# Two SSM input units as split fp32r products, and what moves with them in a one-chip decoder block

## The chip, the cores and the metric

The kernel runs on all 8 cores of one Trainium2 chip. Each core owns 64 of the 512 positions and repeats the work on earlier positions that it needs, so no core waits for another. The time is the device time, in microseconds (us), of the slowest core; one value is the median of several runs.

A core has five engines with queues of their own. TensorE (PE in the profile; PEld is its weight load) multiplies matrices, VectorE is DVE, ScalarE is ACT, GpSimd is POOL, and SyncE (SP) here only issues transfers. An engine works through its own list in order; semaphores order the engines against one another.

## The reference, cut to what matters

A hybrid decoder block: differential attention and a diagonal state-space model (SSM) run side by side, are merged by gates, and an MLP follows. The change touches the SSM's input `u`, the SSM's tables, and the order of the first heads.

```python
proj = rmsnorm(x, g_mix) @ w_in                       # 512 x 1024 times 1024 x 5632
q, k, v, u, gate_a, gate_s = split(proj)              # u: 512 x 512
lb = exp((a_re + 1j * a_im) * exp(log_dt))            # 32 groups x 64 states
bu = einsum('blgh,gph->blgp', u.reshape(b, l, 32, 16), bb)
s = scan(s_t = lb * s_{t-1} + bu_t)                   # over the positions
y = (s.re @ c_re - s.im @ c_im) + d * u
ssm = glu(gelu(y) @ w_glu)
attn = rmsnorm(softmax_1(q, k) @ v - lam * softmax_2(q, k) @ v)
x = x + (sigmoid(gate_a) * attn + sigmoid(gate_s) * ssm) @ w_out
out = rmsnorm(x + relu(rmsnorm(x) @ w1) ** 2 @ w2)
```

All data are float32.

## The kernel before

**Units.** All weights come as 124 "units" of 128 x 1024 floats (512 KB), in the order of their use. Units 0 to 11 are the SSM input (units 0, 3, 6, 9, which the code numbers 0 to 3 in `U_UNIT`) and the queries (the other eight). From unit 12 on, three units make a head: its keys (`K_UNIT`) and two units of gates. From unit 36 on come the "late" units: GLU, values, output projection, MLP. Units before 36 go into a ring of 8 slots, `raw`; a late unit goes into a place listed in `LATE_ORDER`, which is memory that something else has left. SyncE issues all of it from one list written out by hand: `load_unit` waits for the slot's last reader, or for the semaphore that frees the place, so a wait there holds all loads behind it.

**SSM input.** `u_unit` (L1241) multiplies two 128-row blocks of the normalized input `hT` with one unit. Positions are in four tiles of 128. Three are full (L1253, 512 columns in fp32; the trace has two records for each fp32 matmul). The fourth is made of the core's own 64 positions and the first 64 as two half-width matmuls (L1256). ScalarE copies the four tiles to SBUF (`copy_u`).

**Tables.** The SSM state moves by powers of lambda. VectorE builds `lam_t` (128 powers, both parts) by doubling: `grow_tables(l)` makes 2n columns from n with four products, a difference and a sum, and squares the power for the next level (`square_powers`). The same function also doubles `E1`, the "frame", the unit-modulus part of the powers for the core's own 64 positions, in levels 0 to 5: six more instructions a level. TensorE turns `lam_t` (`turn_lam(0)`, then `turn_lam(1)`), ScalarE copies it (`copy_lam`), and `drive` (L1371) multiplies it with `u`. VectorE weighs the result by windows (`read_drive`, L1017). `own_drive` (L1384) needs VectorE to have read the drive from PSUM.

**Heads.** For each head TensorE computes keys (L1309), turns the weights of the head before (`turn_w`, L1334), runs two gate units (L1278) and the scores (L1322). VectorE adds the bias and takes the maximum (`pre`), ScalarE takes the exponential, VectorE scales (`post`). GpSimd masks the bias (L489). The bias of a head is read from DRAM, where ScalarE's queue has written a skewed row (`frow`, at unit 8 in its list); SyncE waits for that write ahead of `load_bias(0)`, at unit 14 in its list. SSM steps fill the places between the heads; the end of an earlier one frees memory for late units.

**Split products.** Further on, attention times the input (`z_tile`) is already computed as three fp32r products, high x high, high x low and low x high (`mm3`, L1221 to L1223), with ScalarE rounding the high part and VectorE or GpSimd subtracting to get the low one.

```python
def mm3(dst, a_hi, a_lo, b_hi, b_lo, start, stop):
    MM(dst, a_hi, b_hi, start=start, stop=False)
    MM(dst, a_hi, b_lo, start=False, stop=False)
    return MM(dst, a_lo, b_hi, start=False, stop=stop)
```

Of the kernel before, what the change touches and what calls it, by code (L numbers as in the profile page):

```python
# [26 lines left out]
P = 128  # L27
# [24 lines left out]
U_SLOT = 12  # L52
# [49 lines left out]
def build(nc, x, units, ssm_rates, ssm_bc, cols_of, sub_gain, lambdas, rel_bias, onehot, key_mask, g_final, out):  # L102
# [73 lines left out]
    def late_places(name, places, offset):  # L176
# [9 lines left out]
    xh_p = [xh[:, 2 * (j % 2):2 * (j % 2) + 2, 512 * (j // 2):512 * (j // 2) + 512] for j in range(4)]  # L186
    late = (free_p + bbd_p + tmp_p + xhi_p + bbT_p + bb_p + decay_p + raw_p[0:2] + e1_p + raw_p[2:3] + lam_p + cbd_p + raw_p[3:]
            + qd_p + pk_p + bias_p + xh_p + whi_p + zt_p)
    LATE = len(late)
    L_BBD, L_TMP, L_XHI, L_BBT, L_BB, L_DECAY, L_E1, L_LAM, L_CBD = 9, 10, 11, 13, 14, 15, 18, 21, 25  # L190
    L_RAW = (16, 17, 20, 26, 27, 28, 29, 30)
    L_QD, L_BIAS, L_XH, L_WHI, L_ZT = 31, 33, 34, 38, 40


    LATE_ORDER = [*range(L_XH), *range(8), *range(L_XH, L_ZT), *range(8, 16), *range(L_ZT, LATE)]
    while len(LATE_ORDER) < N_UNITS - U_LATE:
        LATE_ORDER.append(LATE_ORDER[len(LATE_ORDER) - LATE])
    junk = sb("junk", [P, 1024], offset=at["wT"])
    pw = sb("pw", [P, 8, 2, 2, PAIRS], offset=at["Pm"])
    b_nat = sb("b_nat", [P, 2, PAIRS, SSM_GROUP], offset=at["u_sb"] + 2048)  # L200
    bt = sb("bt", [P, 4, PAIRS, SSM_GROUP], offset=at["u_sb"] + 4096)
    c_nat = sb("c_nat", [P, 2, PAIRS, SSM_GROUP], offset=at["u_own"])
    junk2 = sb("junk2", [P, 1024], offset=at["wT"] + 4096)
# [46 lines left out]
    u_copied = sem("u_copied"); u_zeroed = sem("u_zeroed"); tables_seeded = sem("tables_seeded"); spread_zeroed = sem("spread_zeroed")  # L250
    bb_done = sem("bb_done"); bb_spread = sem("bb_spread"); c_spread = sem("c_spread"); lam_built = sem("lam_built")
    decay_set = sem("decay_set")
# [80 lines left out]
    def _(sp):  # L333
# [25 lines left out]
        def load_unit(u):  # L359
# [9 lines left out]
            if place in LATE_ORDER[:n]:  # L369
                last = max(m for m in range(n) if LATE_ORDER[m] == place)  # L370
                sp.wait_ge(unit_used, U_LATE + last + 1)
            elif place == L_BBD:
                sp.wait_ge(bb_turned, 2)
            elif place == L_TMP:
                sp.wait_ge(own_turned, 2)
            elif place == L_XHI:
                sp.wait_ge(drive_mm, 2)
            elif place == L_BBT:
                sp.wait_ge(own_mm, 1)
            elif place == L_BB:  # L380
                sp.wait_ge(s_in_done, 1)
                sp.wait_ge(uT_turned, 1)
            elif place == L_DECAY:
                sp.wait_ge(scanned, 2)
            elif place == L_E1:
                sp.wait_ge(states_done, 2)
            elif place == L_LAM:
                sp.wait_ge(y_mm, 1)
            elif place in L_RAW:
                sp.wait_ge(unit_used, U_LATE - RING + L_RAW.index(place) + 1)  # L390
            elif place == L_QD:
                sp.wait_ge(wT_ready, N_HEADS)
            elif place == L_BIAS:
                sp.wait_ge(score_read, N_HEADS)
            elif place == L_XH:
                sp.wait_ge(z_mm, KT // 2)
            elif place == L_XH + 2:
                sp.wait_ge(z_mm, KT)
            elif place == L_ZT:
                sp.wait_ge(unit_used, U_OUT)  # L400
# [17 lines left out]
        for u in range(U_LATE):  # L418
# [7 lines left out]
            if u == 11:  # L426
                load_masks()
            if u == K_UNIT[3] + 1:
                load_x_own()
# [4 lines left out]
            if u - K_UNIT[3] in range(0, 3 * 5, 3):  # L434
                load_bias((u - K_UNIT[3]) // 3 + 2)
            if u in range(U_SLOT, U_SLOT + L_BBD):
                load_unit(U_LATE + u - U_SLOT)
            if u == K_UNIT[3]:
                load_unit(U_LATE + L_BBD)
                load_unit(U_LATE + L_TMP)  # L440
            if u == K_UNIT[4] + 1:
                for n in range(L_XHI, L_BBT):
                    load_unit(U_LATE + n)
            if u == K_UNIT[5] + 1:
                load_unit(U_LATE + L_BBT)
            if u == K_UNIT[6]:
                load_unit(U_LATE + L_BB)
            if u == K_UNIT[7]:
                load_unit(U_LATE + L_DECAY)
# [62 lines left out]
    def _(act):  # L512
# [35 lines left out]
        nc.scalar.activation(prm[:, 4, :], prm[:, 3, :], ACT.Exp).then_inc(prep_act, 1)  # L548

        def evac(i, src):  # L550

            if i >= 2:
                act.wait_ge(own_turned, i - 1)
            nc.scalar.activation((tmp if i >= T_OUT else tmp_q)[:, i % 2, :], src, COPY).then_inc(own_evac, 1)  # L554
# [17 lines left out]
        def drain_gate(n):  # L572

            g = G_GA + n
            act.wait_ge(unit_used, GROUPS[g][-1] + 1)
            half = slice(256 * (n % 2), 256 * (n % 2) + 256)
            nc.scalar.activation((ga, gs)[n // 2][:, half], ps[:, g % 2, 0:256], ACT.Tanh, scale=0.5).then_inc(drained_act, 1)

# [39 lines left out]
        def copy_u():  # L618

            act.wait_ge(bb_done, 2)  # L620
            act.wait_ge(c_spread, 4)
            nc.scalar.activation(u_own[:, :], ps[0:OWN, B_SSM, :], COPY).then_inc(u_copied, 1)
# [26 lines left out]
        for u in range(U_LATE):  # L649
            if u in K_UNIT[1:]:  # L650
                exps(K_UNIT.index(u) - 1)
            if u == 1:
# [4 lines left out]
                act.wait_ge(prep_act, 2)  # L657
                set_decay()
            if u == 8:
                act.wait_ge(frow_out, 2)  # L660
# [10 lines left out]
            if u in K_UNIT:  # L671
                h = K_UNIT.index(u)
                copy_k(h)
                if h == 0:
                    copy_bbT()
                    copy_uT()
                if h == 1:
                    copy_lam(1)
                if 0 < h <= FIRST:
# [5 lines left out]
                elif h in (2, 4, 6):  # L685
                    drain_gate(h // 2 - 1)
            if u == K_UNIT[0] + 2:
                copy_lam(0)
            if u in (K_UNIT[3] + 1, K_UNIT[4] + 1):
                for t in range(2):  # L690
                    split_xh(2 * ((u - K_UNIT[3]) // 3) + t)
# [70 lines left out]
    def _(dve):  # L762
# [117 lines left out]
        dve.wait_ge(spread_zeroed, 2)  # L880
        for ri in range(2):
            for g2 in range(2):
                rows, c = slice(64 * g2, 64 * g2 + 64), slice(16 * g2, 16 * g2 + 16)
                TS(cbd[rows, ri, :, c], c_nat[rows, ri, :, :], (1.0, -1.0)[ri], None, ALU.mult).then_inc(c_spread, 1)
        dve.wait_ge(bb_done, 2)
# [35 lines left out]
        by_block = "p (b q) -> p b q"  # L921

        def square_powers(l):

# [10 lines left out]
        def grow_tables(l):  # L935
# [9 lines left out]
            link(TT(w[3], t_im[:, :, known], p_re, ALU.mult))  # L945
            if 2 * n <= OWN:
                e = [t[:, 512:512 + PAIRS * n].rearrange("p (b q t) -> p b q t", q=4, t=n) for t in temps]
                a_re, a_im = (pw[:, l, ri, 1, :].rearrange(by_block, b=UT).unsqueeze(3).to_broadcast([P, UT, 4, n])
                              for ri in range(2))
                e_re, e_im = (E1[:, ri, :, :].rearrange("p (q b) t -> p b q t", b=UT) for ri in range(2))  # L950
                link(TT(e[0], e_re[:, :, :, 0:n], a_re, ALU.mult))
                link(TT(e[1], e_im[:, :, :, 0:n], a_im, ALU.mult))
                link(TT(e[2], e_re[:, :, :, 0:n], a_im, ALU.mult))
                link(TT(e[3], e_im[:, :, :, 0:n], a_re, ALU.mult))
            square_powers(l) if 2 * n < WIN else settle()
            link(TT(t_re[:, :, new], w[0], w[1], ALU.subtract))
            link(TT(t_im[:, :, new], w[2], w[3], ALU.add))
            if 2 * n <= OWN:
                link(TT(e_re[:, :, :, n:2 * n], e[0], e[1], ALU.subtract))
                link(TT(e_im[:, :, :, n:2 * n], e[2], e[3], ALU.add))  # L960
            settle()
# [3 lines left out]
        dve.wait_ge(tables_seeded, 6)  # L965
        for l in range(WIN.bit_length() - 1):
            grow_tables(l)
        nc.vector.sem_inc(lam_built, 1)
# [34 lines left out]
        pre(0)  # L1003
        post(0)

        t4 = [rt[:, k, :] for k in range(4)]
# [210 lines left out]
    def _(pe):  # L1217
# [23 lines left out]

        def u_unit(u):
            landed(pe, u)
            i = U_UNIT.index(u)
            for t in range(TOK):
# [221 lines left out]
        for h in range(N_HEADS):  # L1467
# [3 lines left out]
            if h == 0:  # L1471
                turn_group(G_Q + 1)
                turn_bb()
            elif h == 1:
                turn_lam(1)
            elif h == 6:
                readout()
            own_unit(K_UNIT[h] + 1, h_own_rows, None)
            if h == N_HEADS - 1:
                scores(h)  # L1480
            own_unit(K_UNIT[h] + 2, h_own_rows, None)
            if h == 0:
                turn_lam(0)
            elif h == 1:
                drive()
            elif h == 2:
                own_drive()
            if h < N_HEADS - 1:
                scores(h)


# [123 lines left out]
```

## Time and profile before

| | |
|---|---|
| time, median of 3 runs | 267.06 us (266.58 to 268.11) |
| the profiled execution | 268.79 us, of which the span from first to last instruction of the slowest core is 267.0 us |
| spans of the eight cores | 263.9 to 267.0 us |
| TensorE busy | 258.9 us (97% of the span) |
| VectorE busy | 120.0 us (45%) |
| ScalarE busy | 62.0 us (23%) |
| GpSimd busy | 31.2 us (12%) |
| moved by DMA | 72.0 MB, 270 GB/s over the span |

The profile is of one execution, on the slowest of its cores, here core 6. Times in it are from the start of the span. TensorE's matmuls are pipelined and their ends are modelled, so "busy" is not "at its peak"; what one matmul costs is read from the distance of the starts in a run of them. The span leaves out 1.8 us around it that the time has.

### The profile page before, as it was taken

The numbers are of one execution on the slowest core, as the hardware profiler recorded it, in microseconds if no ns is written. First come the engines' busy times: TensorE is split into PE (matmuls) and PEld (weight loads), VectorE is DVE, ScalarE is ACT, GpSimd is POOL, SyncE is SP. The second block draws the span as 40 slices with busy tenths as digits, with TensorE's granted clock in tenths as the row PEclk, the third lists the DMA queues.
The fourth block names the chain that finished last, engine by engine and source line by source line (L and its number), as shares of the span: only waits on it lengthen the run. The fifth ranks groups of instructions, "written<-read, shape, count | busy, mean of one in ns | idle before, by whom it ended". The sixth has DMA issues, their size and how long they took to land.

```text
span 267.0 us, 4213 instructions; the slowest of 8 cores (263.9 to 267.0 us)
## 1 busy us (share of the span) xinstructions
PE 258.9 (97%) x1636; PEld 148.8 (56%) x1636; DVE 120.0 (45%) x310; ACT 62.0 (23%) x131; POOL 31.2 (12%) x39
## 2 busy tenths in 40 slices
PE   7999999999999999999999999999899999999992
PEld 7954344447485655455465567788636556533330
DVE  0667999994104989889553231111212211210002
ACT  2473021226141113131182233211311011000002
POOL 7000000030101011317151001410000000000000
PEclk9999999999999999999999889999999999999999
DMA  5799999489999998878769979962999999999961
GB/s 144 228 261 276 240 307 344 119 277 303 325 322 297 271 339 251 240 205 248 251 212 327 339 250 304 330 232 56 300 311 330 347 336 348 347 299 321 317 199 39
DMA packets 22603, 72.02 MB, mean 270 GB/s; under 512 B 3096, under 2 KB 3352, under 8 KB 22584
## 3 DMA queue, kind: packets, MB, share of 16 engines
q1 hardware_dynamic: 21952, 70.94, 84.2%
q10 hardware_dynamic: 632, 0.82, 1.3%
q8 instruction: 13, 0.21, 0.3%
q14 instruction: 6, 0.05, 0.1%
HBM read 70.83 MB, written 0.92 MB: 269 GB/s over the span
## 4 chain that ended last, share of the span: by engine, by line
PE 91%; DMA 5%; ACT 1%; DVE 0%; issue 0%; SPq 0%
PE ps L1278 23%; PE ps L1309 21%; PE ps L1449 13%; PE ps L1253 8%; DMA xh<-x 3%; PE ps L1322 3%; PE ps L1221 3%; PE ps L1223 3%; PE ps L1222 3%; PE ps L1334 3%; PE ps L1256 3%; PE ps L1432 2%; DMA raw<-units 2%; PE ps L1287 1%; PE ps L1371 1%; PE ps L1359 1%
## 5 line engine op out<-in xcount | busy, mean ns | idle before, releaser
L1309 PE MATMUL ps<-hT,raw 128*128 128x512 f32 x128 | 56.5, 594 | 0.0
L1309 PEld LDWEIGHTS ps<-hT,raw 128*128 128x128 f32 x128 | 24.2, 190 | 30.5 <-issue 30.5
L489 POOL TENSOR_TENSOR bias<-bias,mask 128x512 f32<-128x512 f32 x8 | 13.5, 1690 | 114.3 <-DMA bias<-frow_dram 114.3
L1278 PE MATMUL ps<-raw,hT 128*64 128x256 f32 x192 | 24.0, 391 | 0.0
L1253 PE MATMUL ps<-raw,hT 128*128 128x512 f32 x48 | 21.7, 601 | 0.0
L1278 PEld LDWEIGHTS ps<-raw,hT 128*64 128x64 f32 x192 | 12.7, 138 | 8.7 <-issue 3.0
L1253 PEld LDWEIGHTS ps<-raw,hT 128*128 128x128 f32 x48 | 8.8, 190 | 12.8 <-issue 12.0
L502 POOL TENSOR_TENSOR xh_lo<-xh,xh_hi 128x512 fp32r<-128x512 f32 x8 | 12.6, 1582 | 28.4 <-ACT xh_hi L610 28.4
L1228 PE MATMUL ps<-ident 128*128 128x128 f32 x82 | 12.8, 321 | 1.8 <-POOL ident L476 1.8
L899 DVE CUSTOM_DVE_ANT_0 Pm<-ps,bias 128x512 f32<-128x512 f32 x8 | 5.5, 690 | 19.2 <-PE ps L1322 19.2
L1198 DVE SCALAR_TENSOR_TENSOR fr<-ps,x_rs 128x256 f32<-128x256 f32 x8 | 3.4, 425 | 23.8 <-PE ps L1287 23.8
L583 ACT ACTIVATE kT<-ps 128x512 f32<-128x512 f32 x8 | 4.8, 598 | 39.4 <-PE ps L1309 39.4
L1228 PEld LDWEIGHTS ps<-ident 128*128 128x128 f32 x82 | 11.8, 170 | 2.6 <-POOL ident L476 1.8
L1221 PE MATMUL ps<-wT_hi,xh_hi 128*128 128x512 f32 x32 | 13.0, 406 | 0.0
L1223 PE MATMUL ps<-wT_hi,xh_lo 128*128 128x512 f32 x32 | 12.5, 390 | 0.0
L1222 PE MATMUL ps<-wT_lo,xh_hi 128*128 128x512 f32 x32 | 12.5, 389 | 0.0
L1209 DVE TENSOR_TENSOR result<-ps,gfin 128x512 f32<-128x512 f32 x1 | 0.7, 693 | 25.7 <-ACT x_sq L752 25.7
L1161 DVE TENSOR_SCALAR ZT<-ps,cols 128x512 f32<-128x512 f32 x4 | 3.0, 750 | 20.1 <-PE ps L1223 20.1
L587 ACT ACTIVATE Pm<-Pm,mx 128x512 f32<-128x512 f32 x8 | 5.8, 724 | 26.0 <-DVE mx L903 26.0
L1334 PEld LDWEIGHTS ps<-combine,Pm 128*128 128x128 f32 x64 | 8.7, 199 | 3.9 <-issue 3.9
L554 ACT ACTIVATE tmp<-ps 128x256 f32<-128x256 f32 x10 | 3.8, 386 | 29.9 <-PE ps L1278 25.8
L1322 PE MATMUL ps<-kT,q_diag 128*128 128x512 f32 x16 | 9.1, 652 | 0.0
(304 smaller groups left out, 402.2 us busy)
## 6 DMA issues: line engine op xcount, KB each, us to landing
raw<-units SPq DMA_DIRECT2D x36, 512.0 KB, 9.2
late_free<-units SPq DMA_DIRECT2D x26, 512.0 KB, 12.8
late_raw<-units SPq DMA_DIRECT2D x16, 512.0 KB, 11.8
late_lam<-units SPq DMA_DIRECT2D x8, 512.0 KB, 11.5
xh<-units SPq DMA_DIRECT2D x6, 512.0 KB, 6.6
xh<-x SPq DMA_DIRECT2D x4, 512.0 KB, 8.4
bias<-frow_dram SPq DMA_DIRECT2D x32, 64.0 KB, 4.1
late_xhi<-units SPq DMA_DIRECT2D x4, 512.0 KB, 11.4
```

Of the source, the lines that this page charges most:

```text
L489: nc.gpsimd.tensor_tensor(bias[:, h % 2, :], bias[:, h % 2, :], mask[:, :], ALU.add).then_inc(bias_masked, 1)
L502: TT(xh_lo[:, :, c], xh[:, :, c], xh_hi[:, k % 4, :, :].bitcast(F32), ALU.subtract).then_inc(xh_lo_done, 1)
L1221: MM(dst, a_hi, b_hi, start=start, stop=False)
L1222: MM(dst, a_hi, b_lo, start=False, stop=False)
L1223: return MM(dst, a_lo, b_hi, start=False, stop=stop)
L1228: nc.tensor.transpose(ps[:, 1, P * t:P * t + P], ident[:, :], ident[:, :])
L1253: mm = MM(ps[:, B_SSM + t, :], hT[:, k, WIN * t - OWN:WIN * t + OWN], w_in, start=(k == 0), stop=(k == KT - 1))
L1278: mm = MM(ps[OWN * e:OWN * e + OWN, group_bank(g), 0:256].rearrange("p (n v) -> p n v", v=P), rows[:, k, :], columns[:, :, e, :], start=(i ...
L1309: mm = MM(ps[:, B_K, :], raw_of(u)[:, k // 4, c], hT[:, k, :], start=(k == 0), stop=(k == KT - 1))
L1322: MM(ps[:, B_ATT, :], q_diag[:, h, :], kT[:, :], start=True, stop=True).then_inc(score_ready, 1)
L1334: mm = MM(turned_w(h)[:, t, :], Pm[:, P * t:P * t + P], combine[:, :], start=True, stop=True)
L1449: mm = MM(ps[OWN * e:OWN * e + OWN, B_MLP, :], rows[:, k, :], raw_of(u)[:, e, :], start=False, stop=stop, tile_position=(0, OWN * e), skip ...
```

## The change

1. SSM input units 2 and 3 (units 6 and 9 in the order of loads) are computed as split fp32r products. ScalarE rounds the two blocks of `hT` and the unit (`uh_hi`, `uw_hi`), VectorE subtracts to get the remainders (`uh_lo`, and `raw_lo` in the unit's own slot). All four position tiles are then full: 24 matmuls of 512 columns a unit.
2. The frame leaves `grow_tables` and becomes `grow_frame`, run after the lambda table and after head 0's `pre` and `post`. The spread of C (`cbd`) goes behind it. Powers and C move to other memory (`x_own`, `ga`), whose users now wait for the frame and the spread.
3. In TensorE's order, `turn_lam(0)` goes one gate unit forward, `turn_lam(1)` goes from head 1 to the end of head 0, `drive` ahead of head 1's gate units, and `own_drive` ahead of head 2's.
4. The split's operands lie in the memory of late places 0 to 5, which are therefore loaded later (two each at units 17 to 19, after the SSM inputs are used). Late units whose places come free elsewhere are issued at other points of SyncE's list; the two frame places now come before two `raw` places, and the four lambda places and the C place before the last head's bias.

```diff
-    late = (... + decay_p + raw_p[0:2] + e1_p + raw_p[2:3] + lam_p + cbd_p + raw_p[3:] ...
+    late = (... + decay_p + e1_p + raw_p[0:2] + lam_p + cbd_p + raw_p[2:] ...
-    L_RAW = (16, 17, 20, 26, 27, 28, 29, 30)
+    L_RAW = (18, 19, 25, 26, 27, 28, 29, 30)
-    LATE_ORDER = [*range(L_XH), *range(8), *range(L_XH, L_ZT), *range(8, 16), *range(L_ZT, LATE)]
+    FREE = [6, 7, 8, *range(6)]
+    LATE_ORDER = [*FREE, *range(L_BBD, L_XH), *FREE[:8], *range(L_XH, L_ZT), FREE[8], *range(L_BBD, 16), *range(L_ZT, LATE)]
...
 # SyncE
+            elif place < 6:
+                sp.wait_ge(unit_used, U_UNIT[-1] + 1)
-            if u == K_UNIT[3] + 1:
+            if u == K_UNIT[4] + 1:
+                sp.wait_ge(frame_built, 1)
                 load_x_own()
-            if u in range(U_SLOT, U_SLOT + L_BBD):
-                load_unit(U_LATE + u - U_SLOT)
+            if u in (12, 13, 14):
+                load_unit(U_LATE + u - 12)
+            if u in range(17, 20):
+                for n in range(2):
+                    load_unit(U_LATE + 3 + 2 * (u - 17) + n)
...
         for n in range(L_DECAY + 1, L_RAW[2]):
             load_unit(U_LATE + n)
         load_bias(N_HEADS - 1)
...
 # ScalarE (drain_gate(0) and copy_u: the wait for c_spread goes from the second to the first)
+        def split_u(i):
+            k = slice(2 * i - 4, 2 * i - 2)
+            hT_ready(act, 2 * i + 1)
+            nc.scalar.activation(uh_hi[:, k, OWN:], hT[:, 2 * i:2 * i + 2, 0:SEQ - OWN], COPY)
+            nc.scalar.activation(uh_hi[:, k, 0:OWN], hT[:, 2 * i:2 * i + 2, SEQ - OWN:], COPY).then_inc(uh_hi_done, 1)
+            landed(act, U_UNIT[i])
+            nc.scalar.activation(uw_hi[:, i % 2, :], raw[:, U_UNIT[i] % RING, :], COPY).then_inc(uw_hi_done, 1)
...
+            if u == 2:
+                split_u(2)
+            if u == 4:
+                split_u(3)
...
-                if h == 1:
-                    copy_lam(1)
-            if u == K_UNIT[0] + 2:
+            if u == K_UNIT[0] + 1:
                 copy_lam(0)
+                copy_lam(1)
...
 # VectorE
+        def split_u(i):
+            k = slice(2 * i - 4, 2 * i - 2)
+            dve.wait_ge(uh_hi_done, i - 1)
+            TT(uh_lo[:, k, OWN:], hT[:, 2 * i:2 * i + 2, 0:SEQ - OWN], uh_hi[:, k, OWN:].bitcast(F32), ALU.subtract)
+            TT(uh_lo[:, k, 0:OWN], hT[:, 2 * i:2 * i + 2, SEQ - OWN:], uh_hi[:, k, 0:OWN].bitcast(F32), ALU.subtract).then_inc(uh_lo_done, 1)
+            dve.wait_ge(uw_hi_done, i - 1)
+            slot = U_UNIT[i] % RING
+            TT(raw_lo[:, slot, :], raw[:, slot, :], uw_hi[:, i % 2, :].bitcast(F32), ALU.subtract).then_inc(uw_lo_done, 1)
...
         for l in range(WIN.bit_length() - 1):
+            if l == 0:
+                split_u(2)
+            elif l == 4:
+                split_u(3)
             grow_tables(l)
...
         pre(0)
         post(0)
+        dve.wait_ge(lam_turned, 2 * UT)
+        for l in range(OWN.bit_length() - 1):
+            grow_frame(l)
+        nc.vector.sem_inc(frame_built, 1)
+        (the four instructions of the C spread)
...
 # TensorE
         def u_unit(u):
+            if i >= 2:
+                pe.wait_ge(uw_lo_done, i - 1)
+                pe.wait_ge(uh_lo_done, i - 1)
+                for t in range(TOK):
+                    for k in range(2):
+                        rows, c = (slice(None), 2 * i - 4 + k, slice(P * t, P * t + P)), slice(512 * k, 512 * k + 512)
+                        mm = mm3(ps[:, B_SSM + t, :], uh_hi[rows], uh_lo[rows], uw_hi[:, i % 2, c], raw_lo[:, u % RING, c],
+                                 False, i == 3 and k == 1)
+                mm.then_inc(unit_used, 1)
+                return
...
             elif h == 1:
-                turn_lam(1)
+                drive()
+            elif h == 2:
+                own_drive()
             elif h == 6:
                 readout()
             own_unit(K_UNIT[h] + 1, h_own_rows, None)
+            if h == 0:
+                turn_lam(0)
...
             own_unit(K_UNIT[h] + 2, h_own_rows, None)
-            if h == 0:
-                turn_lam(0)
-            elif h == 1:
-                drive()
-            elif h == 2:
-                own_drive()
             if h < N_HEADS - 1:
                 scores(h)
+            if h == 0:
+                turn_lam(1)
```

## Rows read from the trace of the kernel before

**Rows 1.** The page, part 1: busy time, share of the span, instructions.
```profile
PE 258.9 (97%) x1636; PEld 148.8 (56%) x1636; DVE 120.0 (45%) x310; ACT 62.0 (23%) x131; POOL 31.2 (12%) x39
```

**Rows 2.** The cores: span and mean granted TensorE clock of two.
```profile
core 2: 263.9 us, clock 0.998
...
core 6: 267.0 us, clock 0.989
```

**Rows 3.** The chain in order of time: start us, us, what, records.
```profile
37.15 5.35 PE ps L1253 x12
...
44.60 1.72 PE ps L1256 x8
...
63.96 1.90 PE ps L1359 x16
...
66.72 6.87 PE ps L1309 x16
...
82.84 6.87 PE ps L1309 x16
...
90.54 1.88 PE ps L1278 x16
...
149.60 3.31 PE ps L1278 x24
...
160.56 0.43 PE ps L1221
...
168.94 0.86 PE ps L1419 x2
...
183.21 0.23 PE ps L1223
```

**Rows 4.** Windows, core 6: each engine's busy us, granted clock, DMA share, GB/s.
```profile
145.00:160.40 15.40, 15.40 (x101) 9.13 (x99) 3.73 (x11) 4.56 (x10) 0.00 (x0) 0.81 0.89 294
160.50:183.50 23.00, 23.00 (x102) 18.44 (x102) 2.70 (x5) 5.07 (x8) 5.17 (x4) 1.00 0.74 247
```

**Rows 5.** Timeline of VectorE: start us, us, line, what.
```profile
27.65 1.24 DVE L884 TENSOR_SCALAR cbd<-c_nat 64x256 f32<-64x256 f32 x4
...
57.04 2.17 DVE L956 TENSOR_TENSOR lam_t<-em 128x1024 f32<-128x1024 f32 x1
59.13 1.21 DVE L957 TENSOR_TENSOR lam_t<-em 128x1024 f32<-128x1024 f32 x1
...
85.02 4.61 DVE L1017 TENSOR_TENSOR rt<-ps,win_w 128x1024 f32<-128x1024 f32 x4
...
141.91 1.75 DVE L1113 TENSOR_TENSOR wT_lo<-wT,wT_hi 128x1536 fp32r<-128x1536 f32 x1
```

**Rows 6.** Windows of the frame's instructions alone, VectorE: window, length, busy (count).
```profile
30.80:52.40 21.60, 9.80 (x36) 1.00 0.86 274
30.80:39.80 9.00, 3.84 (x24) 1.00 1.00 308
```

**Rows 7.** Timelines of ScalarE and GpSimd.
```profile
35.48 0.39 ACT L554 ACTIVATE tmp_q<-ps 128x256 f32<-128x256 f32 x1 [13.29 <-PE ps L1278]
...
64.58 2.07 ACT L642 ACTIVATE lam_T<-ps 128x512 f32<-128x512 f32 x4 [1.28 <-PE ps L1359]
...
55.87 2.26 POOL L489 TENSOR_TENSOR bias<-bias,mask 128x512 f32<-128x512 f32 x1 [50.00 <-DMA bias<-frow_dram]
```

**Rows 8.** Transfers issued 17.05 to 17.5 (unit 6 at 17.10): KB, us to landing.
```profile
raw<-units SPq DMA_DIRECT2D x1, 512.0 KB, 14.6
```

**Rows 9.** The same, 25.5 to 26.4 (unit 9 at 25.67).
```profile
raw<-units SPq DMA_DIRECT2D x1, 512.0 KB, 10.9
```

**Rows 10.** The same, 54.7 to 55.1 (unit 15 at 54.75).
```profile
raw<-units SPq DMA_DIRECT2D x1, 512.0 KB, 4.7
```

**Rows 11.** Timeline of SyncE's issues.
```profile
52.52 1.72 SPq L416 DMA_DIRECT2D bias<-frow_dram  x4
...
136.23 2.66 SPq L406 DMA_DIRECT2D late_lam<-units  x4
```

More of the change, by code:

```diff
@@ L186, in build @@
     xh_p = [xh[:, 2 * (j % 2):2 * (j % 2) + 2, 512 * (j // 2):512 * (j // 2) + 512] for j in range(4)]
-    late = (free_p + bbd_p + tmp_p + xhi_p + bbT_p + bb_p + decay_p + raw_p[0:2] + e1_p + raw_p[2:3] + lam_p + cbd_p + raw_p[3:]
+    late = (free_p + bbd_p + tmp_p + xhi_p + bbT_p + bb_p + decay_p + e1_p + raw_p[0:2] + lam_p + cbd_p + raw_p[2:]
             + qd_p + pk_p + bias_p + xh_p + whi_p + zt_p)
     LATE = len(late)
-    L_BBD, L_TMP, L_XHI, L_BBT, L_BB, L_DECAY, L_E1, L_LAM, L_CBD = 9, 10, 11, 13, 14, 15, 18, 21, 25
-    L_RAW = (16, 17, 20, 26, 27, 28, 29, 30)
+    L_BBD, L_TMP, L_XHI, L_BBT, L_BB, L_DECAY, L_E1, L_LAM, L_CBD = 9, 10, 11, 13, 14, 15, 16, 20, 24
+    L_RAW = (18, 19, 25, 26, 27, 28, 29, 30)
     L_QD, L_BIAS, L_XH, L_WHI, L_ZT = 31, 33, 34, 38, 40
-    LATE_ORDER = [*range(L_XH), *range(8), *range(L_XH, L_ZT), *range(8, 16), *range(L_ZT, LATE)]
+    FREE = [6, 7, 8, *range(6)]
+    LATE_ORDER = [*FREE, *range(L_BBD, L_XH), *FREE[:8], *range(L_XH, L_ZT), FREE[8], *range(L_BBD, 16), *range(L_ZT, LATE)]
     while len(LATE_ORDER) < N_UNITS - U_LATE:
         LATE_ORDER.append(LATE_ORDER[len(LATE_ORDER) - LATE])
+    uh_hi = sb("uh_hi", [P, 4, SEQ], F32R, offset=at["free"])
+    uh_lo = sb("uh_lo", [P, 4, SEQ], F32R, offset=at["free"] + 8192)
+    uw_hi = sb("uw_hi", [P, 2, 1024], F32R, offset=at["free"] + 16384)
+    raw_lo = sb("raw_lo", [P, RING, 1024], F32R, offset=at["raw"])
     junk = sb("junk", [P, 1024], offset=at["wT"])
-    pw = sb("pw", [P, 8, 2, 2, PAIRS], offset=at["Pm"])
+    pw = sb("pw", [P, 8, 2, 2, PAIRS], offset=at["x_own"])
     b_nat = sb("b_nat", [P, 2, PAIRS, SSM_GROUP], offset=at["u_sb"] + 2048)
     bt = sb("bt", [P, 4, PAIRS, SSM_GROUP], offset=at["u_sb"] + 4096)
-    c_nat = sb("c_nat", [P, 2, PAIRS, SSM_GROUP], offset=at["u_own"])
+    c_nat = sb("c_nat", [P, 2, PAIRS, SSM_GROUP], offset=at["ga"])
     junk2 = sb("junk2", [P, 1024], offset=at["wT"] + 4096)
@@ L250, in build @@
     u_copied = sem("u_copied"); u_zeroed = sem("u_zeroed"); tables_seeded = sem("tables_seeded"); spread_zeroed = sem("spread_zeroed")
-    bb_done = sem("bb_done"); bb_spread = sem("bb_spread"); c_spread = sem("c_spread"); lam_built = sem("lam_built")
+    uh_hi_done = sem("uh_hi_done"); uw_hi_done = sem("uw_hi_done"); uh_lo_done = sem("uh_lo_done"); uw_lo_done = sem("uw_lo_done")
+    bb_done = sem("bb_done"); bb_spread = sem("bb_spread"); c_spread = sem("c_spread"); lam_built = sem("lam_built"); frame_built = sem("frame_built")
     decay_set = sem("decay_set")
@@ L440, in _ @@
                 load_unit(U_LATE + L_TMP)
-            if u == K_UNIT[4] + 1:
+            if u == K_UNIT[4]:
                 for n in range(L_XHI, L_BBT):
                     load_unit(U_LATE + n)
-            if u == K_UNIT[5] + 1:
+            if u == K_UNIT[5]:
                 load_unit(U_LATE + L_BBT)
-            if u == K_UNIT[6]:
+            if u == K_UNIT[5] + 2:
                 load_unit(U_LATE + L_BB)
-            if u == K_UNIT[7]:
+            if u == K_UNIT[6] + 2:
                 load_unit(U_LATE + L_DECAY)
@@ L576, in drain_gate @@
             half = slice(256 * (n % 2), 256 * (n % 2) + 256)
+            if n == 0:
+                act.wait_ge(c_spread, 4)
             nc.scalar.activation((ga, gs)[n // 2][:, half], ps[:, g % 2, 0:256], ACT.Tanh, scale=0.5).then_inc(drained_act, 1)
@@ L620, in copy_u @@
             act.wait_ge(bb_done, 2)
-            act.wait_ge(c_spread, 4)
             nc.scalar.activation(u_own[:, :], ps[0:OWN, B_SSM, :], COPY).then_inc(u_copied, 1)
@@ L880, in _ @@
         dve.wait_ge(spread_zeroed, 2)
[L881 to L884, printed above, removed]
         dve.wait_ge(bb_done, 2)
@@ L945, in grow_tables @@
             link(TT(w[3], t_im[:, :, known], p_re, ALU.mult))
[L946 to L954, printed above, removed]
             square_powers(l) if 2 * n < WIN else settle()
@@ L957, in grow_tables, with grow_frame @@
             link(TT(t_im[:, :, new], w[2], w[3], ALU.add))
-            if 2 * n <= OWN:
-                link(TT(e_re[:, :, :, n:2 * n], e[0], e[1], ALU.subtract))
-                link(TT(e_im[:, :, :, n:2 * n], e[2], e[3], ALU.add))
+            settle()
+        def grow_frame(l):
+            n = 1 << l
+            e = [rt[:, j, 0:PAIRS * n].rearrange("p (b q t) -> p b q t", q=4, t=n) for j in range(4)]
+            a_re, a_im = (pw[:, l, ri, 1, :].rearrange(by_block, b=UT).unsqueeze(3).to_broadcast([P, UT, 4, n]) for ri in range(2))
+            e_re, e_im = (E1[:, ri, :, :].rearrange("p (q b) t -> p b q t", b=UT) for ri in range(2))
+            link(TT(e[0], e_re[:, :, :, 0:n], a_re, ALU.mult))
+            link(TT(e[1], e_im[:, :, :, 0:n], a_im, ALU.mult))
+            link(TT(e[2], e_re[:, :, :, 0:n], a_im, ALU.mult))
+            link(TT(e[3], e_im[:, :, :, 0:n], a_re, ALU.mult))
+            settle()
+            link(TT(e_re[:, :, :, n:2 * n], e[0], e[1], ALU.subtract))
+            link(TT(e_im[:, :, :, n:2 * n], e[2], e[3], ALU.add))
             settle()
@@ L1004, in _ @@
         post(0)
+        dve.wait_ge(lam_turned, 2 * UT)
+        for l in range(OWN.bit_length() - 1):
+            grow_frame(l)
+        nc.vector.sem_inc(frame_built, 1)
+        for ri in range(2):
+            for g2 in range(2):
+                rows, c = slice(64 * g2, 64 * g2 + 64), slice(16 * g2, 16 * g2 + 16)
+                TS(cbd[rows, ri, :, c], c_nat[rows, ri, :, :], (1.0, -1.0)[ri], None, ALU.mult).then_inc(c_spread, 1)
         t4 = [rt[:, k, :] for k in range(4)]
@@ L1242, in u_unit @@
         def u_unit(u):
+            i = U_UNIT.index(u)
+            if i >= 2:
[8 more added lines that the diff above has]
+                return
             landed(pe, u)
-            i = U_UNIT.index(u)
             for t in range(TOK):
```

## The prediction, made before the changed kernel was run

> **What bounds the kernel now.** I read the page first: TensorE's busy share says whether another engine could be the bound [rows 1]. Then the cores, because the metric is the slowest of eight [rows 2]. Then the chain of work that ended last, in order of time, which gives each stage of TensorE a start and a length [rows 3]; the windows, for the granted clock [rows 4]; and last the timelines of the engines and the transfers that the edit touches [rows 5 to 11]. The reader is to see that TensorE is busy 97% of the span, and that from the first projection to the last row of the MLP one piece of the chain on TensorE begins where the last one ended. So a microsecond taken from TensorE's list is worth a microsecond, as long as everything that TensorE waits for is also there a microsecond sooner. That second half is the real question. VectorE builds its tables beside the same projections, 9.80 us of them for the frame [rows 6], and the edit gives it more to do there.
>
> **What TensorE saves.** An SSM input unit is 7.07 us: 5.35 us for the three full tiles and 1.72 us for the tile of two halves [rows 3]. Units 2 and 3 each become 4 tiles x 2 row blocks x 3 products = 24 fp32r matmuls of 128x512. The trace has this very form in the z tiles: 96 of them from 160.56 to 183.44 us, less 0.86 us for the two records of the seed at 168.94, is 22.02 us, or 0.229 us each [rows 3]. So 24 x 0.229 = 5.51 us. Saved: 7.07 - 5.51 = 1.56 us a unit, 3.11 us for both. Loading weights is in both figures. Transposes, drive and own drive only change places in TensorE's order and cost the same.
>
> **The operands of unit 2.** ScalarE rounds, VectorE subtracts. Unit 2's weights are the seventh load: issued at 17.10 us and landed 14.6 us later, at 31.7 [rows 8]. ScalarE's copies of 512 columns take 2.07/4 = 0.52 us [rows 7], so 1024 take about 1.03: 32.8. VectorE's subtraction into fp32r takes 1.75 us for 1536 columns [rows 5], so about 1.17 for 1024: 33.9. TensorE wants them at 37.15 - 1.72 = 35.4 [rows 3]: 1.5 us to spare.
>
> **The operands of unit 3.** VectorE goes on from 33.9 with levels 0 to 3 of the lambda table. Those levels took 9.0 us, 3.84 of them in the frame's 24 instructions [rows 6]. Taking these out leaves 5.2 us if they overlapped nothing, and more since each overlaps its neighbour; I take 5.8. Then a split of 2048 columns, 2.4 us: ready at 42.1. TensorE arrives at 44.60 - 1.56 = 43.0 [rows 3]: 0.9 us to spare. The weights themselves are not late: issued at 25.67 and landed 10.9 us later, at 36.6 [rows 9], rounded by 37.6. I cost it at 0; if the levels did not shrink at all, 9.0 instead of 5.8, TensorE would stand for 2.3 us.
>
> **What queues behind ScalarE's wait.** The second split waits for that landing with the first query evacuation behind it, which ran at 35.48 us [rows 7] and now starts at 37.6, 2.1 us later. TensorE turns that group only after unit 2, at about 41, so it does not notice. But the write of the bias row follows on the same queue, and SyncE stands waiting for that write until 52.5 us [rows 11] before it issues key unit 15. That issue at 54.75 becomes 56.9; at 4.7 us to landing [rows 10] it is there at 61.6. Head 1's keys want it at 66.72 - 3.11 + 1.9 (the second transposes, now ahead of them) = 65.5 [rows 3]. Cost 0, with 3.9 us as cover on this core. The six late loads moved to unit 17 and after go into slots of the same queue and stand behind the same wait as before; the key and gate units that used to alternate with them get ahead.
>
> **The lambda table and the drive.** The table was done at 59.13 + 1.21 = 60.3 [rows 5]. From 42.1 the levels that ran from 39.8 on need 60.3 - 39.8 = 20.5 less the frame's other 5.96 [rows 6], so it is done at 56.7. TensorE's first transposes stood at 63.96 and, one gate unit (half of 1.88 us) earlier in the list, now want it at 63.96 - 0.94 - 3.11 = 59.9 [rows 3]. Cost 0, 3.2 us spare.
>
> **The frame, put behind the first softmax.** Scores of head 0 end at 66.72 - 3.11 = 63.6. ScalarE must first copy all eight lambda blocks: the last transposes end at 65.5, the last copy at 66.1, then the exponential and VectorE's scaling, about 1.4 us (under the 2.18 from the end of head 1's scores to the drive's reading [rows 3, 5]): the frame begins at 67.5. It has 36 instructions, 9.80 us [rows 6], perhaps 0.5 more with its own waits, and the C spread of 1.24 [rows 5]: it ends between 78.5 and 79.0. Head 1's scores end at 82.84 - 3.11 = 79.7. Cover: an idle VectorE. If it overran, own drive would feel it. That step now sits ahead of the gate units, at 90.54 - 3.11 = 87.4, and it needs the reading of the drive, which ended at 85.02 + 4.61 = 89.63 [rows 5] and now at 86.5. So 0.9 us spare, plus 0.7 before it.
>
> The row speaks of a collision here. VectorE's addition at 57.04 took 2.17 us and its twin at 59.13 took 1.21, while GpSimd's masking ran from 55.87 for 2.26 [rows 5, 7]. Head 1's masking will fall into the frame, so the frame may end 0.96 us later, still inside the 1.6. The Trainium skill, page "SBUF — State Buffer", section "SBUF: two separate sides", says that a VectorE instruction with two SBUF inputs and a GpSimd instruction that reads SBUF lock each other out for a whole instruction, and whoever comes first keeps the ports. By that rule the frame loses up to GpSimd's 2.26 us and own drive could be 0.7 late. I stay with the row. Two more waits come with the move: SyncE's for the frame ahead of its rows of x, and ScalarE's for the C spread ahead of the first gate. The first stands on SyncE behind a bias load that already waits for head 1's scores to be read, and VectorE reads those after the frame; the second stands behind head 2's keys, at 86.6, 7 us after the spread. Cost 0 for both.
>
> **Moved loads at the end of the heads.** The bias of head 7 now stands behind five more loads on SyncE, which wait for the readout. They were issued from 136.23 us [rows 11], so now from 133.1, and the bias from about 135.3. The rows nearest give 4.7 us to landing with little ahead in the queue and 14.6 with six loads ahead [rows 8, 10]; with five ahead at a moment when the queue has had some 6 us to drain I take 9.5, so 144.8, and 146.5 after masking. Scores end at 149.60 - 3.11 = 146.5, and the transposes that need the result come 3.3 us later [rows 3], of which the softmax needs 2.2. Cost 0; at 14.6 us to landing masking would end at 151.6 and TensorE would stand 4.0 us. The loads that follow wait on TensorE's own progress (slots used, z tiles done) and come earlier with it.
>
> **The sum.** The profiled execution took 268.79 us, its span 267.0 and 1.8 around it. 268.79 - 3.11 = 265.7. That execution lies 1.73 above the median of the runs shown, 267.06; against the median it is 267.06 - 3.11 = 263.95, so 263.9.
>
> **Rivals.**
> (a) A new wait of about a microsecond: own drive behind the frame, unit 3's operands, or the last head's bias. A slip of 2 us against margins of 0.9 and 1.1 leaves 0.9 to 1.1; the time is some 265. For it: the margins are small. Against: three would have to be wrong in one direction to add up.
> (b) The clock. Core 6 was granted 0.81 from 145 to 160.4 us, and 15.4 x 0.19 = 2.9 us of it explains most of the gap between it and core 2 [rows 2, 4]. It lies between the two levels of 1.2 and 2.4 GHz and came on plain fp32 matmuls; the z tiles, all fp32r, ran at 1.00 right behind it [rows 4]. If the new fp32r stretch brought one more such stretch to the slowest core, 2.9 of the 3.11 are given back: 266.8. The Trainium skill, page "TensorE: Matmul & The Clock Gate", section "Seeing it yourself", tells of a current limiter that holds a die at 13/16 of the clock under dense matmuls on several cores; 0.81 fits that figure, but the z tiles at 1.00 do not fit that it "holds it while the load lasts". The reverse, a run without any such stretch, gives about 262.6.
> (c) Slower: the bias row's write. If it ends late enough, keys of head 1 wait on all that SyncE holds back. To lose more than is gained, unit 15 must land 3.11 us after it is wanted, at 68.6 instead of 61.6; 4.5 us after, at 70.0, the kernel is slower by over 0.5%, at 268.5. The row of core 6 leaves 7 us to that; a landing of 4.7 us would have to become 12.
> (d) No change, since operands come so late that TensorE stands for what it saved: the last head's bias at its upper end (4.0 of 3.11), or unit 3's operands at theirs (2.3) with the second microsecond of (a); 266.2 to 268.
>
> **How the numbers follow.** My case 0.68, (a) 0.13, (b) 0.09, (c) 0.05, (d) 0.05. My case by itself is 262.9 to 264.9, by how the clock falls on the slowest core. The range takes in (a), the run without a slow stretch, and the lower part of (b): 262.4 to 266.2. A measurement of this kernel tells 0.5%, 1.3 us, from no change. Faster by more than that (under 265.7): my case and (a), with a little of them lost to the clock, 0.80. Within: (b), (d), 0.14. Slower: (c) and a second clock stretch, 0.06.
>
> **What would show it.** Right: both units 24 matmuls in about 5.5 us, head 0's keys at 50.4 instead of 53.5, no idle of TensorE at own drive, head 1's keys or the last transposes, the z tiles at 157.4, and the frame on VectorE between 67 and 80. Wrong: TensorE idle before unit 3 until a subtraction, the drive reading ending after 87.4, SyncE's load of unit 15 landing after 65.5, or a 0.81 that begins in units 2 and 3.

## The result and the profile after

| | before | after |
|---|---|---|
| median of four runs, us | 267.29 (266.58 to 268.11) | 271.01 (269.26 to 271.11) |
| spans of the eight cores in the profiled run, us | 263.9 to 267.0 | 262.7 to 268.9 |
| TensorE busy on the slowest core | 258.9 us, 97% | 256.4 us, 95% |

The ratio after to before is 1.0123, with a 95% interval of 1.0072 to 1.0174: slower by about 1.2%, where 263.9 us was forecast. (The ratio goes by the means of the runs, the 3.7 us that the time rose by is the distance of the medians.) TensorE does have less to do, and yet the kernel is slower. Ratios, here and below, go by fast runs alone; two of ten runs of fill_stall and one of before were slow ones, 7 to 18% longer, which moves the medians by less than 0.1 us. The profile of after is of core 5. First the page (busy time; then the chain that ended last, by engine):

```profile
PE 256.4 (95%) x1644; PEld 151.9 (56%) x1644; DVE 123.2 (46%) x316; ACT 65.9 (24%) x137; POOL 25.6 (10%) x39
...
PE 85%; DMA 7%; SPq 2%; DVE 2%; ACT 2%; issue 1%; POOL 0%; DVEq 0%; ACTq 0%
```

Something other than TensorE now sets the end for a part of the span: issues of SyncE, and a transfer. The cores say that it does not do so everywhere alike (span, mean granted clock):

```profile
core 2: 263.4 us, clock 0.999
core 3: 268.2 us, clock 0.986
...
core 5: 268.9 us, clock 0.987
core 6: 262.7 us, clock 1.000
```

Cores 2 and 6 are faster than any core of before [rows 2], five others are at 266.9 us and more. So look first at what should have become shorter, in the windows of units 2 and 3 on core 5 (each engine's busy us, granted clock, DMA share, GB/s):

```profile
36.12:41.79 5.67, 5.67 (x27) 4.63 (x26) 5.50 (x25) 2.82 (x4) 0.00 (x0) 1.00 0.58 139
43.88:49.56 5.68, 5.68 (x27) 4.43 (x28) 5.58 (x14) 0.00 (x0) 0.00 (x0) 1.00 0.97 326
```

A unit takes 5.67 us instead of 7.07 [rows 3], at full clock. That part came. Then the chain of core 5 in order of time, from the readout to the z tiles, which shows where it went:

```profile
133.29 1.12 PE ps L1453 x60
...
135.79 1.62 SPq L414
...
137.45 1.22 SPq L414
...
140.12 8.76 DMA bias<-frow_dram
...
148.96 1.27 POOL bias L501
...
150.35 0.69 DVE Pm L920
...
151.27 0.82 ACT Pm L610 x2
...
152.77 1.97 PE ps L1391 x8
154.74 7.71 PE ps L1335 x48
```

The pieces on L1453 are the readout, those on L1391 the transposes of head 7's weights, those on L1335 the GLU units. Here, and nowhere else after the first projection, the chain leaves TensorE for a long stretch. It goes through SyncE's issues of the lambda and C places, then the transfer of head 7's bias, its masking on GpSimd, and the softmax, to the transposes of head 7's weights. TensorE's waits (engine, line, who released it, us in total, times, longest) say how long it stood there:

```profile
PE ps L1391 <- DVE combine L933: 2.9, 1, 2.9
```

And what came next was slow too. The 48 records of the GLU units take 7.71 us; before, the same code took 6.43 us on core 6 at a granted clock of 0.81 [rows 4], and 5.33 us on core 5 at 1.00. The window says why:

```profile
152.70:159.55 6.85, 6.78 (x32) 4.59 (x34) 1.62 (x5) 0.66 (x2) 0.00 (x0) 0.50 0.88 276
```

The granted clock is 0.50, which is the lower of TensorE's two levels (1.2 of 2.4 GHz). It had been at 1.00 until TensorE stood waiting.

### The profile page after: what moved, and what is told of

Same layout as the page of the kernel before. It is cut to its first block, busy times and chain, and to the rows that moved or that the text cites. A ratio compares the mean times of both kernels' runs of the same rounds, so it can differ in the third digit from the quotient of the medians.

```text
span 268.9 us, 4247 instructions; the slowest of 8 cores (262.7 to 268.9 us)
## 1 busy us (share of the span) xinstructions
PE 256.4 (95%) x1644; PEld 151.9 (56%) x1644; DVE 123.2 (46%) x316; ACT 65.9 (24%) x137; POOL 25.6 (10%) x39
## 4 chain that ended last, share of the span: by engine, by line
PE 85%; DMA 7%; SPq 2%; DVE 2%; ACT 2%; issue 1%; POOL 0%; DVEq 0%; ACTq 0%
PE ps L1335 21%; PE ps L1366 18%; PE ps L1506 13%; PE ps L1268 4%; PE ps L1270 4%; PE ps L1269 4%; PE ps L1310 4%; DMA xh<-x 4%; DMA bias<-frow_dram 3%; PE ps L1391 3%; PE ps L1379 2%; PE ps L1489 2%; SPq L414 1%; PE ps L1428 1%; PE ps L1344 1%; PE ps L1313 1%
## 5 line engine op out<-in xcount | busy, mean ns | idle before, releaser
L1335 PE MATMUL ps<-raw,hT 128*64 128x256 f32 x192 | 23.8, 386 | 0.0
L501 POOL TENSOR_TENSOR bias<-bias,mask 128x512 f32<-128x512 f32 x8 | 10.4, 1296 | 131.5 <-DMA bias<-frow_dram 131.5
L1335 PEld LDWEIGHTS ps<-raw,hT 128*64 128x64 f32 x192 | 12.5, 136 | 7.8 <-issue 2.4
L1275 PE MATMUL ps<-ident 128*128 128x128 f32 x82 | 12.0, 308 | 1.8 <-POOL ident L488 1.8
L1391 PEld LDWEIGHTS ps<-combine,Pm 128*128 128x128 f32 x64 | 9.1, 208 | 6.7 <-DVE combine L933 3.4
L1275 PEld LDWEIGHTS ps<-ident 128*128 128x128 f32 x82 | 11.0, 162 | 2.6 <-POOL ident L488 1.8
L514 POOL TENSOR_TENSOR xh_lo<-xh,xh_hi 128x512 fp32r<-128x512 f32 x8 | 10.1, 1277 | 18.7 <-ACT xh_hi L633 18.7
L1391 PE MATMUL ps<-combine,Pm 128*128 128x64 f32 x64 | 9.0, 288 | 2.9 <-DVE combine L933 2.9
L1310 PE MATMUL ps<-raw,hT 128*128 128x512 f32 x24 | 10.8, 601 | 0.0
L1335 PE MATMUL ps<-late_free,yg 128*64 128x256 f32 x64 | 9.7, 470 | 0.0
```

Source lines behind the costliest of these rows:

```text
L501: nc.gpsimd.tensor_tensor(bias[:, h % 2, :], bias[:, h % 2, :], mask[:, :], ALU.add).then_inc(bias_masked, 1)
L514: TT(xh_lo[:, :, c], xh[:, :, c], xh_hi[:, k % 4, :, :].bitcast(F32), ALU.subtract).then_inc(xh_lo_done, 1)
L1275: nc.tensor.transpose(ps[:, 1, P * t:P * t + P], ident[:, :], ident[:, :])
L1310: mm = MM(ps[:, B_SSM + t, :], hT[:, k, WIN * t - OWN:WIN * t + OWN], w_in, start=(k == 0), stop=(k == KT - 1))
L1335: mm = MM(ps[OWN * e:OWN * e + OWN, group_bank(g), 0:256].rearrange("p (n v) -> p n v", v=P), rows[:, k, :], columns[:, :, e, :], start=(i ...
L1391: mm = MM(turned_w(h)[:, t, :], Pm[:, P * t:P * t + P], combine[:, :], start=True, stop=True)
```

## The experiments

The theory after reading this: the split saves what it should, less a little; the loss is one late bias, which costs a wait of up to 3.4 us, and the halved clock behind that wait. The rivals are that the fp32r products, the moved tables or the moved drives cost something of their own, and that the clock fell for another reason. All six kernels were timed against the kernel before on the same chip; before was 267.31 us in the first four and 267.30 in the last two.

**bias_first.** The one transfer is put ahead of the five loads.

```diff
-        for n in range(L_DECAY + 1, L_RAW[2]):
+        for n in range(L_DECAY + 1, L_LAM):
             load_unit(U_LATE + n)
         load_bias(N_HEADS - 1)
-        for n in range(L_RAW[2], N_UNITS - U_LATE):
+        for n in range(L_LAM, N_UNITS - U_LATE):
             load_unit(U_LATE + n)
```

> The changed kernel with the bias of head 7 issued ahead of the four lambda places and the C place, all else as changed. Theory (the late bias is the whole loss: 2.9 us of waiting at the transposes of head 7 and 3.4 us of half clock behind it on core 5): no wait there, no stretch at 0.5, slowest core about 262.6, time 263.5 to 265.5, faster than before by 2 to 3.5 us. Rival (the fp32r units, the frame's place or the moved drive cost something of their own): over 267.

Measured: 265.7 us (264.85 to 266.21), ratio 0.9937 [0.9911, 0.9963]. All eight spans are 261.0 to 263.0 us. Timelines of SyncE and GpSimd on its slowest core, core 7, and the chain at the same place:

```profile
129.49 1.95 SPq L424 DMA_DIRECT2D bias<-frow_dram  x4
134.85 2.59 SPq L414 DMA_DIRECT2D late_lam<-units  x4
...
138.62 1.27 POOL L501 TENSOR_TENSOR bias<-bias,mask 128x512 f32<-128x512 f32 x1 [8.67 <-DMA bias<-frow_dram]
```
```profile
146.42 1.06 PE ps L1379 x2
147.47 2.74 PE ps L1335 x24
150.21 1.03 PE ps L1391 x8
151.25 5.33 PE ps L1335 x48
156.58 0.43 PE ps L1268
```

The bias is masked 6.5 us before the scores begin, TensorE does not wait, and the GLU units take 5.33 us. No core waits at those transposes, and none has a stretch at 0.50. The theory holds, though the time is 0.2 us above the upper end of what was expected.

**bias_after_readout.** Does the bias come late because SyncE waits for the readout first, or because of the loads ahead of it? The same edit as above, with one line more:

```diff
+        sp.wait_ge(y_mm, 1)
         load_bias(N_HEADS - 1)
```

> As the run before, but SyncE first waits for the readout, as it does in the changed kernel, and then issues the bias ahead of the five loads. Theory A (the loads ahead of it are the cost, 4.2 us of issuing and some 9 us in the queue): the bias is issued at about 134.5, lands by 140, no wait, the same time as bias_first within 0.5 us. Theory B (the wait for the readout is the cost): the wait at the transposes stays 1 us or more and time is 267 or more.

Measured: 265.0 us (264.76 to 266.18), ratio 0.9927 [0.9908, 0.9946]. SyncE and GpSimd on core 7:

```profile
135.80 1.71 SPq L424 DMA_DIRECT2D bias<-frow_dram  x4
137.61 2.91 SPq L414 DMA_DIRECT2D late_lam<-units  x4
...
141.11 2.87 POOL L502 TENSOR_TENSOR bias<-bias,mask 128x512 f32<-128x512 f32 x1 [11.30 <-DMA bias<-frow_dram]
```

The bias was issued 6 us later than in bias_first and masking began 5 us after the first issue; no core waited at the transposes, and the times of the two kernels overlap (their medians are 0.7 us apart, where 0.5 was expected). Theory A: it is the loads ahead, not the wait for the readout.

**old_bias_late.** The loss without the change: the kernel before, with only the bias put behind the same five loads and one of a `raw` place.

```diff
-        for n in range(L_DECAY + 1, L_RAW[2]):
+        for n in range(L_DECAY + 1, L_CBD + 1):
             load_unit(U_LATE + n)
         load_bias(N_HEADS - 1)
-        for n in range(L_RAW[2], N_UNITS - U_LATE):
+        for n in range(L_CBD + 1, N_UNITS - U_LATE):
             load_unit(U_LATE + n)
```

> The kernel before with one edit: the bias of head 7 is issued behind the lambda places and the C place. Theory: bias issued about 140 to 142, landed 150.5, masked 151.8, 2.2 us later than the softmax wanted it, of which 1.0 was spare: TensorE waits 1 to 1.5 us, plus up to 3.4 us where the clock halves: 268.4 to 272. Rival (the loss belongs to the split or the moved tables): as before, 266.5 to 268.

Measured: 272.57 us (271.14 to 273.68), ratio 1.0200 [1.0153, 1.0247], a little past the upper end. On its slowest core, core 4: SyncE's issue, GpSimd's masking, TensorE's wait, and the window behind it:

```profile
139.86 2.76 SPq L416 DMA_DIRECT2D bias<-frow_dram  x4
...
151.02 1.26 POOL L489 TENSOR_TENSOR bias<-bias,mask 128x512 f32<-128x512 f32 x1 [21.97 <-DMA bias<-frow_dram]
```
```profile
PE ps L1334 <- DVE combine L912: 3.4, 1, 3.4
```
```profile
155.70:159.10 3.40, 3.40 (x20) 2.19 (x21) 1.19 (x3) 0.66 (x2) 0.00 (x0) 0.56 0.75 207
```

A wait at the same place and a fall of the clock behind it, with no split, no moved table and no moved drive in the kernel. The rival that the split or the moves cost this time is out. The cores also part the two losses. Cores 0 and 3 waited 2.9 and 2.7 us and kept a granted clock of 1.00; core 1 waited 1.9 us, and its clock fell to 0.50. So not every wait of this length brings the lower clock, and what decides it is not shown.

**fill_stall.** The changed kernel, its late bias left in, with work for TensorE in the place of the wait: 26 idle transposes, which add nothing to the result.

```diff
             if u == U_GLU + 1:
+                for _ in range(26):
+                    nc.tensor.transpose(ps[:, B_K, 0:P], ident[:, :], ident[:, :])
                 turn_w(N_HEADS - 1)
```

> The changed kernel with 26 idle transposes of 128x128 (about 2.9 us, into a free bank; they change nothing in the result) ahead of the transposes that wait for head 7's bias. Theory (the clock's fall is a second loss behind the wait, since TensorE stood idle): the late bias stays, no stretch at 0.5, slowest core 265 to 266, time 267 to 268, so 3 to 4 us under the changed kernel. Rival (the clock falls for another reason, or is no loss): 270 or more.

Measured: 268.33 us, ratio 1.0035 [1.0009, 1.0061], against 1.0123 for the changed kernel. Timeline of TensorE and the window on core 7, its slowest:

```profile
149.84 3.06 PE L1557 MATMUL ps<-ident 128*128 128x128 f32 x26
152.73 1.04 PE L1391 MATMUL ps<-combine,Pm 128*128 128x64 f32 x8
153.70 5.40 PE L1335 MATMUL ps<-late_free,yg 128*64 128x256 f32 x48
```
```profile
145.00:162.00 17.00, 17.00 (x130) 12.00 (x130) 4.33 (x12) 4.00 (x9) 3.74 (x3) 1.00 0.97 306
```

The bias is as late as in the changed kernel (masking began at 148.82 on this core), but the clock stays at 1.00, on all eight cores, and the GLU units take 5.40 us instead of 7.71. So the halved clock is a second loss: it came only where TensorE stood idle, and with the same products and no idle stretch it did not come. It is worth 2.4 us of the time by the ratios, 2.7 by the medians. The time is 0.3 us above what was expected.

**no_split.** What is the split alone worth? bias_first with units 2 and 3 as plain fp32.

```diff
 # ScalarE
-            if u == 2:
-                split_u(2)
-            if u == 4:
-                split_u(3)
 # VectorE
-            if l == 0:
-                split_u(2)
-            elif l == 4:
-                split_u(3)
 # TensorE
-            if i >= 2:
+            if i >= 4:
```

> bias_first with SSM input units 2 and 3 back to plain fp32 products and without the rounding and subtracting for them; frame, order of the drives and loads as in bias_first. Theory (the whole gain is the split, 5.67 instead of 7.07 us a unit, and the new order costs 0.3 us): 2.8 us over bias_first on TensorE, 267.4 to 268.5, same as the kernel before. Rival (the moved tables and drives give something of their own): 266.5 or less.

Measured: 267.85 us (267.25 to 269.23), ratio 1.0022 [1.0001, 1.0043]. The chain shows 1.72 and 5.35 us for each unit, as before [rows 3]. The split is worth 2.1 us of the time (267.85 against 265.7), and the moved tables, drives and loads give nothing by themselves. TensorE's own length, from the first SSM unit to the last row of the MLP, says the same without the scatter of the runs: 243.4 us on most cores here, 240.4 in bias_first, 242.9 on the cores of before that kept a clock of 1.00. The split saves 3.0 us of it, and the new order costs 0.5.

**frame_early.** Is the move of the frame needed? bias_first with the frame back in the levels of the lambda table.

```diff
 # grow_tables, between the four products and square_powers
+            if 2 * n <= OWN:
+                (the four products of the frame, as in the kernel before)
 # and after the two new parts of the table
+            if 2 * n <= OWN:
+                link(TT(e_re[:, :, :, n:2 * n], e[0], e[1], ALU.subtract))
+                link(TT(e_im[:, :, :, n:2 * n], e[2], e[3], ALU.add))
...
-        for l in range(OWN.bit_length() - 1):
-            grow_frame(l)
```

> bias_first with the frame's 36 instructions back inside the levels of the lambda table, so that only that move is undone. Theory (the move is what lets VectorE take the subtractions): unit 3's subtraction some 2 us later, so a wait of about 1.5 us there, and the table done about 8.75 us later, at some 64.7, where TensorE wants it at 61 less what it already stood: 3 to 4.5 us of waiting in all and perhaps a half clock behind it, 268.5 to 273. Rival (VectorE had the time anyway): 265 to 266.5 as bias_first.

Measured: 274.23 us (273.43 to 274.68), ratio 1.0254 [1.0224, 1.0284], over the upper end. TensorE's waits on its slowest core, core 0:

```profile
PE ps L1426 <- DVEq L1019: 3.4, 1, 3.4
PE ps L1278 <- DVE raw_lo L952: 3.0, 1, 3.0
```

The first is for the lambda table, the second, earlier in time, for unit 3's remainder, twice what was expected. On this core the granted clock is 0.50 from 66 to 72 us, from the end of the wait for the table on. Behind the other wait, of 3.0 us, it stays at 1.00, as the window shows:

```profile
46.50:53.30 6.80, 6.80 (x36) 5.20 (x38) 6.73 (x20) 1.11 (x2) 0.00 (x0) 1.00 0.63 159
```

Core 1 stood 2.7 and 3.4 us at the same two places and kept 1.00 throughout. So the split pays only with the frame out of the way, and, again, a wait of some 3 us may bring the lower clock or may not.

## Why the prediction was wrong

**Right: the bound.** TensorE's list is what the time is made of. Where little or nothing was late, a shorter list gave a shorter time (bias_first, and cores 2 and 6 of after, which waited 1.7 and 0.8 us for the bias and kept their clock).

**Right in kind, a tenth too large: the saving.** A unit takes 5.67 us and not 5.51, because the first matmul of each unit costs 0.43 us and not 0.23; I had spread one such start over 96. That is 2.80 us saved for 3.11. Not in the sum at all: "only change places and cost the same". Single gate units between other steps cost 1.01 us instead of half of 1.88, and the first scores 1.06 instead of 0.86: some 0.3 us more. From the first unit to the last row of the MLP, core 2's TensorE needs 240.4 us in bias_first against 242.9 before, 2.5 us less. The times of bias_first and bias_after_readout fell by 1.6 and 2.3 us; the rest lies in when the slowest core begins and is not settled. So even without the late bias the time, 265.7 and 265.0, stays over the 263.9 of the sum.

**Right: the operands.** On core 5 unit 2's remainder was there at 33.9 us and unit 3's at 42.1, the two figures of the working. The timeline of VectorE:

```profile
32.69 1.23 DVE L952 TENSOR_TENSOR raw_lo<-raw,uw_hi 128x1024 fp32r<-128x1024 f32 x1 [0.95 <-ACT uw_hi L569]
...
40.84 1.22 DVE L952 TENSOR_TENSOR raw_lo<-raw,uw_hi 128x1024 fp32r<-128x1024 f32 x1
...
54.73 1.22 DVE L980 TENSOR_TENSOR lam_t<-em 128x1024 f32<-128x1024 f32 x1
...
70.24 1.21 DVE L989 TENSOR_TENSOR rt<-E,pw 128x64 f32<-128x64 f32 x1
71.37 0.21 DVE L990 TENSOR_TENSOR rt<-E,pw 128x64 f32<-128x64 f32 x1
...
83.40 4.61 DVE L1064 TENSOR_TENSOR rt<-ps,win_w 128x1024 f32<-128x1024 f32 x4
```

Core 7 had waits there, of 0.5 and 0.3 us, and core 0 one of 0.2. The lambda table was done at 55.95 us, where 56.7 was reckoned. That these figures were right only with the frame moved is shown by frame_early.

**Right at no cost: the frame behind the softmax, and the collision.** It began at 68.6 and the C spread ended at 81.2, 1.1 and some 2.2 us later than reckoned and 0.1 us after head 1's scores. The reading of the drive ended at 88.0, past the 87.4 that the prediction gave as a sign of being wrong; own drive had itself moved to 88.8, so it did not wait. GpSimd's masking did fall into the frame, from 70.10 for 1.27 us: an instruction that takes 0.21 us took 1.21 and ended within 0.1 us of it. The loss is 1.0 us, where 0.96 was reckoned. The Trainium skill, page "SBUF — State Buffer", section "SBUF: two separate sides", has the pair of ports locked for the whole of an instruction; these two rows agree with it, where the rows of before only showed a doubling [rows 5].

**Right at no cost: the bias row's write.** Key unit 15 was issued at 58.07 us, not 56.9, and took 6.2 us to land, not 4.7. It was there at 64.3, and head 1's keys began at 66.71, right behind the transposes: 2.4 us to spare, where 3.9 was reckoned.

**Wrong: the moved loads at the end of the heads.** This is the step that failed. It put the bias of head 7 behind five more loads, reckoned issue at 135.3, landing at 144.8 and masking done by 146.5, and gave "Cost 0". On core 5 the loads began at 134.5, 0.7 us of that from a later start. Their five issues took 4.2 us and not 2.2: two of them stood for 1.62 and 1.22 us. The bias was issued from 138.7, its last part landed at 148.9, and masking ended at 150.2. The softmax wanted it at 147.0, so it was 3.2 us late. The spare was not 1.1 either: the 3.31 us between scores and transposes [rows 3] was read in the stretch at 0.81 [rows 4], and at 1.00 the same work takes 2.74 (the chain of bias_first above). From the masking to the transposes core 5 then took 2.5 us, so 0.3 was spare, and the wait is 2.9.

The reckoning knew both ends, 0 and 4.0 us, took a landing time from between two rows that were far apart, and left the upper end to the rivals, as one of three small waits in (a) and as a part of "no change". The rows for these very loads are in the trace of before. The four lambda places were issued from 136.23 for 2.66 us [rows 11], and the C place right behind them:

```profile
138.93 1.19 SPq L406 DMA_DIRECT2D late_cbd<-units  x1
```

That is 3.9 us for the five, and they took 8.8 us (the median of the four) and 10.4 us to land. With these rows the bias would have been issued at 133.1 + 3.9 = 137.0 and reckoned to land at about 147.4, 0.9 us after the softmax wanted it even without the masking.

**Missing: what follows from a wait.** The price of the upper end was the wait alone, 4.0 us of 3.11. On six cores, which waited 2.4 to 3.4 us, TensorE's granted clock fell to 0.50; on core 2, which waited 1.7, and core 6, which waited 0.8, it did not. On core 5 the transposes of head 7 and the GLU units took 1.97 + 7.71 us instead of 1.03 + 5.33 in bias_first: 3.3 us more. In sum: - 2.8 for the split, + 0.3 for the order, + 2.9 for the wait, + 3.3 for the clock is + 3.7. TensorE's own length bears this out: 246.7 us on core 5 against 242.9 on cores of before that kept a clock of 1.00, + 3.8. That the times also differ by 3.7 is in part luck: in the profile of before the slowest cores, 6 and 7, needed 245.4 to 245.5 us, with the stretch at 0.81 [rows 4], and the cores do not all begin at the same moment.

**Wrong: the rival on the clock.** It had fp32r products bring a stretch at 0.81. None came on any core in the profile of after, and the split units ran at 1.00. The clock did matter, but behind an idle TensorE. The Trainium skill, page "TensorE: Matmul & The Clock Gate", section "What's actually happening", says that the lower clock is the default and that activity releases it; by that, filling the wait should keep the clock, and fill_stall agrees: 1.00 and 5.40 us.

## What to carry to other kernels

When loads are put in another order on one queue, price each small transfer that is now behind big ones by the rows of those same loads (their issue times and their time to landing), and hold it against the time at which its reader wants it. A spare must be read at the clock at which the stage will run. A wait of TensorE of a few microseconds must be priced with the clock that may fall behind it: on core 5 that cost as much as the wait, while other waits of 2.7 to 3.4 us in these runs cost nothing more. And an edit with several parts can hide a gain behind one line: here the parts that were meant to be hard were all in time, and putting one transfer ahead turned + 1.2% into - 0.6%.

## What the runs showed of the hardware

That the clock fell behind a wait was not expected at this size. In the profile of after, cores 6 and 2 waited 0.8 and 1.7 us at that place and kept 1.00; the six cores that waited 2.4 to 3.4 us fell to 0.50. In old_bias_late it was less tidy: one core that waited 1.9 us fell and two that waited 2.7 and 2.9 did not. What decides between such cores is open.

The stretches at 0.81 of the kernel before [rows 4] did not appear in the profile of after or of any experiment. Whether the change has a part in that, or the chip and the moment, was not tried.
